# RWKV inverse: a new order of the three queues, one term bank for each half, and TensorE's levels written out

### What does this kernel compute?

```python
def rwkv7_time_mix(p, mu, w0, w2, a0, a2, g2, k_k, k_a, r_k, lnx_w, lnx_b):
    ...
    def step(S, inp):
        r_t, w_t, k_t, v_t, a_t, b_t = inp
        sa = jnp.einsum('bhvk,bhk->bhv', S, a_t)
        S = S * w_t[:, :, None, :] + sa[..., None] * b_t[:, :, None, :] + v_t[..., None] * k_t[:, :, None, :]
        return S, jnp.einsum('bhvk,bhk->bhv', S, r_t)

    S0 = jnp.zeros((B, H, N, N), jnp.float32)
    _, y = lax.scan(step, S0, xs)
    y = jnp.moveaxis(y, 0, 1)
    mean = jnp.mean(y, axis=-1, keepdims=True)
    var = jnp.mean(jnp.square(y - mean), axis=-1, keepdims=True)
    y = ((y - mean) * lax.rsqrt(var + GN_EPS)).reshape(B, T, D_RWKV) * lnx_w + lnx_b
    bonus = jnp.sum(r * k * r_k, axis=-1, keepdims=True) * v
    return (y + bonus.reshape(B, T, D_RWKV)) * g

def nsa_attention(p, pe_k, pe_v, ck1, ck2, cv1, cv2):
    ...
    def compress(z, pe, w1, w2):
        ...
        return jax.nn.gelu(blk @ w1) @ w2

    k_cmp = compress(kc, pe_k, ck1, ck2)
    v_cmp = compress(vc, pe_v, cv1, cv2)
```

### Which lines change?

The calls are the same ones, put in another order on three queues. The eight calls by token stand behind the levels; they use the banks of the joins where they used one pair of banks for all. The term bank of `grow_xt` becomes two banks, one for each half. The compressor stands further ahead, and so do the splits of the first four tiles of the output projection. TensorE's levels 2 to 4 become a loop that joins both halves and then grows both; the waits stand at the calls.

```diff
...
         def two_banks(a, c0, n, z):
             return ps[:, a:a + 2, c0:c0 + n].rearrange("p x (z v) -> p x z v", z=z)
-        JOIN_BANKS, TOKEN_BANKS, TERM_BANK, SA_BANKS, STATE_BANKS, Y_BANKS = (0, 4), 2, 6, 0, 4, 2
+        JOIN_BANKS, TERM_BANKS, TOKEN_BANKS, SA_BANKS, STATE_BANKS, Y_BANKS = (0, 4), (6, 3), 2, 0, 4, 2
         sa, kav = by_token(knew), by_token(r_raw)
         states = f0_flat[:, 0:3 * PAIRS * HD].rearrange("p (c j v) -> p c j v", c=3, j=PAIRS)
...
                                    stop=(n % 2 == 1 and r >= 4), skip_group_check=True)
                 mm.then_inc(S("cmp_block_used"), 1)
-            tokens_made = [0]
             def by_token(bank, lhs, rhs, p):
-                if tokens_made[0] > 0:
-                    pe.wait_ge(S("tokens_kept"), tokens_made[0])
-                tokens_made[0] += 1
                 by_quarter(bank, lhs, rhs, PAIR[p]).then_inc(S("tokens_made"), 1)
             def turn_tokens(bank, src, p):
...
-            def grown(x, m, level):
-                return level
-            def joined(m, level):
-                if level == 1:
-                    pe.wait_ge(S("products_masked"), 6 + 2 * m)
-                else:
-                    pe.wait_ge(S(f"xi_grown_{m}"), level - 1)
+            LAST = LEVELS - 2
+            def joined(m):
                 by_quarter(JOIN_BANKS[m], lambda c, j: wtb[:, c * PAIRS + j, 0:HD],
                            lambda c, j, hs: xi[hs, c * PAIRS + j, :], PAIR[m]).then_inc(S(f"joins_{m}"), 1)
-            def grow_xi(m, level):
-                pe.wait_ge(S(f"join_kept_{m}"), level)
-                if level > 1:
-                    pe.wait_ge(S(f"xt_grown_{m}"), level - 1)
+            def grow_xi(m):
                 by_quarter(JOIN_BANKS[m], lambda c, j: xt[:, c * PAIRS + j, :],
                            lambda c, j, hs: pb[hs, c * PAIRS + j, :], PAIR[m]).then_inc(S(f"xi_terms_{m}"), 1)
-            def grow_xt(m, level):
-                pe.wait_ge(S(f"join_kept_{m}"), level)
-                if m == 0 and level == 1:
-                    pe.wait_ge(S("products_masked"), 8)
-                elif m == 0:
-                    pe.wait_ge(S("xt_grown_1"), level - 1)
-                else:
-                    pe.wait_ge(S("xt_grown_0"), level)
-                if level > 1:
-                    pe.wait_ge(S(f"xt_grown_{m}"), level - 1)
-                by_head(TERM_BANK, lambda c, j: pb[:, c * PAIRS + j, :], lambda c, j, hs: xt[hs, c * PAIRS + j, :],
+            def grow_xt(m):
+                by_head(TERM_BANKS[m], lambda c, j: pb[:, c * PAIRS + j, :], lambda c, j, hs: xt[hs, c * PAIRS + j, :],
                         PAIR[m]).then_inc(S(f"xt_terms_{m}"), 1)
             def bonus(f):
...
                                    pt_cmp.rearrange("p t q -> p (t q)"), start=True, stop=True)
                 mm.then_inc(S("cmp_products"), 1)
...
-            joined(0, 1)
             bonus(0)
-            grow_xi(0, 1)
-            joined(1, 1)
-            grow_xt(0, 1)
+            pe.wait_ge(S("products_masked"), 6)
+            joined(0)
+            hidden(2)
+            pe.wait_ge(S("products_masked"), 8)
+            joined(1)
+            pe.wait_ge(S("join_kept_0"), 1)
+            grow_xi(0)
+            grow_xt(0)
             bonus(1)
-            grow_xi(1, 1)
-            joined(0, 2)
-            grow_xt(1, 1)
-            hidden(2)
-            grow_xi(0, 2)
-            joined(1, 2)
-            grow_xt(0, 2)
             hidden(3)
-            grow_xi(1, 2)
-            joined(0, 3)
-            grow_xt(1, 2)
+            pe.wait_ge(S("join_kept_1"), 1)
+            grow_xi(1)
+            grow_xt(1)
+            cmp_folded()
+            for level in range(2, LEVELS - 1):
+                for m in range(2):
+                    pe.wait_ge(S(f"xi_grown_{m}"), level - 1)
+                    joined(m)
+                for m in range(2):
+                    pe.wait_ge(S(f"xt_grown_{m}"), level - 1)
+                    pe.wait_ge(S(f"join_kept_{m}"), level)
+                    grow_xi(m)
+                    grow_xt(m)
+            pe.wait_ge(S("xi_grown_0"), LAST)
+            joined(0)
+            cmp_compressed()
+            pe.wait_ge(S("xi_grown_1"), LAST)
+            joined(1)
+            pe.wait_ge(S("join_kept_0"), LEVELS - 1)
+            pe.wait_ge(S("xt_grown_0"), LAST)
+            grow_xt(0)
+            value_tokens(JOIN_BANKS[0], 0)
+            pe.wait_ge(S("cmp_scalar"), 3)
             pe.wait_ge(S("bonus_kept"), 2)
-            value_tokens(0)
-            grow_xi(0, 3)
-            joined(1, 3)
-            grow_xt(0, 3)
-            cmp_folded()
-            grow_xi(1, 3)
-            value_tokens(1)
-            joined(0, 4)
-            grow_xt(1, 3)
+            cmp_scores(2, 0)
+            cmp_scores(2, 1)
+            pe.wait_ge(S("join_kept_1"), LEVELS - 1)
+            value_tokens(JOIN_BANKS[1], 1)
+            key_values(JOIN_BANKS[0], 0)
+            pe.wait_ge(S("join_kept_1"), LEVELS - 1)
+            pe.wait_ge(S("xt_grown_1"), LAST)
+            grow_xt(1)
+            pe.wait_ge(S("tokens_kept"), 2)
             pe.wait_ge(S("rk_ready"), 2)
-            turn_tokens(TOKEN_BANKS, bb, 0)
-            grow_xi(0, 4)
-            joined(1, 4)
-            grow_xt(0, 4)
-            turn_tokens(TOKEN_BANKS, bb, 1)
-            grow_xi(1, 4)
-            key_values(0)
-            joined(0, 5)
-            grow_xt(1, 4)
-            cmp_compressed()
-            joined(1, 5)
-            key_values(1)
-            pe.wait_ge(S("join_kept_0"), 5)
-            cmp_scores(0, 0)
-            cmp_scores(0, 1)
-            grow_xt(0, 5)
-            turn_tokens(TOKEN_BANKS, key_raw, 0)
-            grow_xt(1, 5)
+            turn_tokens(JOIN_BANKS[1], bb, 0)
+            pe.wait_ge(S("tokens_kept"), 3)
+            turn_tokens(JOIN_BANKS[0], key_raw, 0)
+            pe.wait_ge(S("xt_grown_1"), LEVELS - 1)
+            pe.wait_ge(S("cmp_vector"), 3)
+            key_values(TOKEN_BANKS, 1)
...
                 pe.wait_ge(S("y_squares"), cp + 1)
                 pe.matmul(ps[:, bank, :], C("head_ones"), ysq, start=True, stop=True).then_inc(S("y_sums"), 1)
+            pe.wait_ge(S("tokens_kept"), 5)
+            pe.wait_ge(S("xt_grown_0"), LEVELS - 1)
+            sa_of(0)
+            state_ahead(0)
             pe.wait_ge(S("tokens_kept"), 6)
-            pe.wait_ge(S("xt_grown_0"), LEVELS - 1)
-            pe.wait_ge(S("cmp_vector"), 3)
-            sa_of(0)
+            turn_tokens(TOKEN_BANKS, bb, 1)
+            cmp_turn()
+            state_after(0)
+            pe.wait_ge(S("tokens_kept"), 7)
             turn_tokens(TOKEN_BANKS, key_raw, 1)
-            pe.wait_ge(S("tokens_kept"), 7)
-            state_ahead(0)
-            state_after(0)
-            cmp_turn()
             from_state(1)
             state_ahead(1)
             sa_of(1)
             pe.wait_ge(S("tokens_kept"), 8)
             outputs((0,))
             state_after(1)
-            pe.wait_ge(S("xt_grown_1"), LEVELS - 1)
+            from_state(2)
             cmp_values(6)
-            from_state(2)
             state_ahead(2)
+            sa_of(2)
             outputs((1,))
-            sa_of(2)
+            state_after(2)
+            from_state(3)
             pe.wait_ge(S("normed"), normed("mixer2", 3))
             out_part(2, 0, 0, 0)
-            state_after(2)
-            out_part(2, 0, 0, 1)
-            from_state(3)
             output_sums(0, 5)
             sa_of(3)
-            out_part(2, 0, 1, 0)
+            out_part(2, 0, 0, 1)
             pe.wait_ge(S("sa_kept"), 4)
             pe.wait_ge(S("y_weighted"), 1)
             outputs((2, 3))
+            out_part(2, 0, 1, 0)
+            output_sums(1, 0)
             out_part(2, 0, 1, 1)
-            output_sums(1, 0)
             out_part(2, 0, 2, 0)
             out_part(2, 0, 2, 1)
             out_part(2, 0, 3, 0)
...
             keep_join(0, 1)
             keep_join(1, 1)
+            act.wait_ge(S("cmp_block_used"), 4)
+            act.activation(hsb.rearrange("p x c -> p (x c)"), ps[:, 7, :], ACT.Copy).then_inc(S("cmp_scalar"), 1)
             keep_join(0, 2)
             keep_join(1, 2)
-            act.wait_ge(S("cmp_block_used"), 4)
-            act.activation(hsb.rearrange("p x c -> p (x c)"), ps[:, 7, :], ACT.Copy).then_inc(S("cmp_scalar"), 1)
-            keep_join(0, 3)
-            keep_tokens(1, TOKEN_BANKS, v_tok, 0)
-            keep_join(1, 3)
-            keep_tokens(2, TOKEN_BANKS, v_tok, 1)
-            keep_join(0, 4)
             act.wait_ge(S("cmp_vector"), 1)
             step(act.activation(gel, gel, ACT.Exp, scale=-GELU))
             step(act.activation(gel, gel, ACT.Ln, bias=C("one")))
             act.activation(gel, gel, ACT.Exp, scale=-1.0).then_inc(S("cmp_scalar"), 1)
-            keep_tokens(3, TOKEN_BANKS, b_tok, 0)
+            keep_join(0, 3)
+            keep_join(1, 3)
+            split_hi(T_OUT2)
```

(87 more changed lines are left out.)

### What did one profiled run look like?

The page is one execution under the profiler, slowest core; times in us unless marked ns, Lnnn a source line. Parts: engine busy times, 40 slices in busy tenths (PEclk is TensorE's granted clock), DMA queues, the critical chain, the costliest instruction groups (busy, mean ns, idle before and its releaser), DMA issues.

```text
span 727.6 us, 15431 instructions
## 1 busy us (share of the span) xinstructions
PE 699.5 (96%) x6106; PEld 607.7 (84%) x6106; DVE 523.9 (72%) x957; ACT 417.7 (57%) x738; POOL 15.7 (2%) x23
## 2 busy tenths in 40 slices
PE   6999999999999999998999999887999999999996
PEld 5877877988888888888888887776988888888886
DVE  4574557677999995457667995546779989995456
ACT  5555556675666665337887664233676666665342
POOL 0000000110000000000100000000020000000000
PEclk9999999999999999999999999989999999999998
DMA  6631331446765455443443333300535555555531
GB/s 237 218 138 59 116 116 59 174 133 226 276 233 207 173 190 215 173 174 117 174 150 133 125 117 118 120 4 23 204 125 203 202 174 193 207 176 180 206 135 58
DMA packets 16738, 113.78 MB, mean 156 GB/s; under 512 B 2000, under 2 KB 2128, under 8 KB 3632
## 3 DMA queue, kind: packets, MB, share of 16 engines
q1 hardware_dynamic: 15984, 109.22, 42.5%
q0 software_dynamic: 704, 3.85, 1.6%
HBM read 112.01 MB, written 1.05 MB: 155 GB/s over the span
## 4 chain that ended last, share of the span: by engine, by line
PE 80%; DVE 8%; ACT 5%; issue 3%; DMA 3%; DVEq 0%; SPq 0%; ACTq 0%
PE ps L622 20%; PE ps L624 10%; PE ps L684 9%; PE ps L597 7%; PE ps L599 6%; PE ps L598 6%; PE ps L686 4%; DMA ring<-in_weights 2%; PE ps L1019 2%; ACT w_hi L1563 2%; DVE w_lo L2048 2%; PE ps L1006 2%; PE ps L1087 1%; DVE acts L2250 1%; PE ps L1099 1%
## 5 line engine op out<-in xcount | busy, mean ns | idle before, releaser
L2048 DVE TENSOR_TENSOR w_lo<-ring,w_hi 128x1024 fp32r<-128x1024 f32 x193 | 235.5, 1222 | 91.4 <-ACT w_hi L1563 89.9
L1563 ACT ACTIVATE w_hi<-ring 128x1024 fp32r<-128x1024 f32 x193 | 203.2, 1055 | 107.7 <-PE ps L686 51.7
L622 PE MATMUL ps<-acts,w_hi 128*128 128x512 f32 x704 | 246.6, 393 | 1.0 <-ACT act_in L1716 0.8
L624 PE MATMUL ps<-acts,w_lo 128*128 128x256 f32 x704 | 197.4, 280 | 0.0
L622 PEld LDWEIGHTS ps<-acts,w_hi 128*128 128x128 f32 x704 | 132.2, 188 | 31.8 <-DVE acts L2250 1.9
L597 PE MATMUL ps<-acts,w_hi 128*128 128x256 f32 (+1 forms) x456 | 136.5, 299 | 2.8 <-DVE acts L2634 1.9
L624 PEld LDWEIGHTS ps<-acts,w_lo 128*128 128x128 f32 x704 | 132.3, 188 | 0.1
L599 PE MATMUL ps<-acts,w_lo 128*128 128x256 f32 (+1 forms) x456 | 129.4, 284 | 0.0
L598 PE MATMUL ps<-acts,w_hi 128*128 128x256 f32 (+1 forms) x456 | 129.2, 283 | 0.0
L597 PEld LDWEIGHTS ps<-acts,w_hi 128*128 128x128 f32 x456 | 85.8, 188 | 14.3 <-issue 9.0
L684 PE MATMUL ps<-hid,w_hi 128*128 (+1 forms) x272 | 94.4, 391 | 0.0
(11 more groups left out here) (389 smaller groups left out, 943.0 us busy)
## 6 DMA issues: line engine op xcount, KB each, us to landing
ring<-in_weights SPq DMA_DIRECT2D x101, 1024.0 KB, 4.7
res<-in_xT SPq DMA_DIRECT2D x2, 544.0 KB, 4.1
ring<-in_weights SPq DMA_DIRECT2D x2, 512.0 KB, 5.6
cst<-in_consts POOLq DMA_DIRECT2D x1, 1024.0 KB, 5.3
out_features<-yT SPq DMA_DIRECT2D x4, 256.0 KB, 2.2
cst<-in_consts POOLq DMA_DIRECT2D x1, 945.5 KB, 4.9
vec<-in_vecs POOLq DMA_DIRECT2D x1, 677.0 KB, 4.2
cst<-in_consts POOLq DMA_DIRECT2D x1, 656.0 KB, 10.0
```

The costliest lines, as they stand in the source:

```text
L622: pe.matmul(ps[:, bank, :].rearrange("p (x t) -> p x t", x=2), w_hi[:, slot, k, :], acts[:, :, at, 0:SEQ], start=(k == 0), stop=(k == KT - ...
L624: return pe.matmul(ps[:, bank, 0:SEQ], w_lo[:, slot, k, :], act_hi[:, at, 0:SEQ], start=False, stop=(k == KT - 1), skip_group_check=True)
L1563: act.activation(w_hi[:, t % SLOTS].rearrange("p k c -> p (k c)"), ring[:, b % RING, half].rearrange("p k c -> p (k c)"), ACT.Copy)\
L2048: dve.tensor_tensor(w_lo[:, t % SLOTS].rearrange("p k c -> p (k c)"), ring[:, b % RING, half].rearrange("p k c -> p (k c)"), w_hi[:, t % S ...
```

### How fast was the old version?

| what | value |
|---|---|
| median of three runs | 728.54 us |
| the profiled execution, its own time | 729.65 us |
| its span in the profile | 727.6 us |
| granted TensorE clock, mean | 0.993 |
| PE busy | 699.5 us (96%) |
| DVE busy | 523.9 us (72%) |
| ACT busy | 417.7 us (57%) |
| chain of work that ended last: PE / DVE / ACT / issue / DMA | 80 / 8 / 5 / 3 / 3% |

### What was predicted before the run?

PE was taken to set the pace from 503.1 us on, so earlier gains pass through: -6.6 (levels) + 1 (stretch behind) - 0.5 (output split), about -6 us from 728.5, gives 722.5 us, range 717.5 to 728.5 us.

### What happened to the run time?

Run time went down by 0.84%.

The changed kernel took 722.45 us (median of six runs, 722.02 to 725.13), the kernel before 728.75 us beside it: a ratio of 0.9916, 95% interval 0.9896 to 0.9935, so about 6.1 us less by the ratio. The profiled execution took 722.12 us, with a span of 720.1 us against 727.6. Of the busy times PE fell from 699.5 to 695.8 us; DVE and ACT kept theirs within 1.1 us.

What follows compares the result with a forecast made beforehand.

Steps and rivals of the forecast that it cites:

- the change acts ahead of the output projection and passes to the end whole: Between 449.0 and 503.1 us: time won or lost there passes on nearly whole, as PE is then busy 22.25 of 22.40 us.
- the gaps in the levels came from the term bank that the two halves shared: In the levels: 6.3 us of PE gaps, the longest from waiting on the shared bank; some 2 us of gaps should remain.
- the five groups of calls by token leave the levels and shorten them: In the levels: five groups, about 0.55 us each, move behind, leaving 24.6 us of PE work; stretch 27 us, 6.6 less.
- the stretch behind the levels would cost 1 us more, at a low clock: The 8.80 us after the levels gets the five groups: about 8 us at full clock, 11 to 12 at half; 10 taken.
- one output split fewer in VectorE's chain would give 0.5 us: In the last 11.70 us, where PE is busy 7.92: one output split leaves VectorE's chain, about 0.5 us less.
- the way to slower that the prediction named: PE drops to half clock within the emptier levels: 12 us more, kernel near 734 us; chance of slower overall 0.12.

### Why the time came out as predicted, and by which steps

The predicted 722.5 us met the measured 722.45, and 6 us of gain met 6.1. But the steps don't all stand. The levels in which the inverse grows gave 1.3 us less than predicted, and the stretch behind them came out 1.4 us better: two errors cancelled, and that part of the hit is luck.

- **That the change acts ahead of the output projection and passes to the end whole: right.** What follows the output parts takes 201.0 us before and after.
- **That the gaps in the levels came from the term bank that the two halves shared: wrong.** With one bank put back in the changed kernel, and the waits for it, the kernel took 723.05 us and kept the whole gain (ratio 0.9916 with it, 0.9916 with two). The trace of the kernel before gives the gaps of 1.40, 0.96 and 1.27 us as "issue", which is time without a wait. All three lie in the middle of a call, and from each to the next PE runs 127 matmuls or twice that.
- **That the five groups of calls by token leave the levels and shorten them: right, and the main cause.** To the end of the last join, 27 us were predicted and 27.4 measured. Cut there, the old kernel took 32.7 us and not the 33.6 that the prediction started from, so 5.3 us were won and not 6.6. But the groups were priced at 0.55 us of PE each, with the freed gaps as a separate gain of some 4 us. The levels run by the number of PE's instructions: 31.3 ns for each matmul record before, 30.8 after. 128 fewer records make 128 x 31 ns = 4.0 of the 4.5 us that the levels lost up to the compressor's scores. With five calls put back among the levels in a kernel otherwise like the changed one with a single term bank, 4.4 of the 6.1 us were lost again.
- **That the stretch behind the levels would cost 1 us more, at a low clock: wrong in sign.** From the last join to the first `sa_of` it took 8.1 us, not the predicted 10, with the clock at 1.00; the old kernel took 8.5 us between the same calls. From the scores to the turn it fell from 10.3 to 8.0 us although its records rose from 218 to 291. Some 1.4 us of that is the clock: with wide matmuls added to the old levels it stayed at 1.00 there, and this stretch took 8.8 to 8.9 us.
- **That one output split fewer in VectorE's chain would give 0.5 us: the gain is there, but not shown to come from the split.** From the first `sa_of` to the end of the output parts it was 1.1 us (36.4 to 35.3 us). From the compressor's turn to the first output part the changed kernel took 11.6 us. With the calls by token moved alone, and the splits late, it took 11.1 us, and with a single term bank in the changed kernel 11.0 us, so the early splits show no gain there. What the trace shows is PE's wait for VectorE at the first output part, which fell from 1.86 to 0.65 us: two calls of the state chain now stand ahead of it, and the output parts without them take 21.7 instead of 23.5 us.

That PE is paced by blocks of instructions is read from the traces, and no run changes the number of instructions alone. The evidence is threefold. The gaps lie inside calls, 127 or 128 matmul records or a multiple of that apart, in the old order and the new. In the changed kernel three of them end 2.3 to 2.7 us after a 16 KB transfer on the instruction queue, and they recur at its pace. And four wide matmuls put into the changed levels, which kept PE busy 2.2 us more in few instructions, left their 29.5 us as they were; the kernel took 723.53 us. The Trainium skill, "Runtime: NRT & Kernel Launch", section "Instruction fetch mechanics", says that a sequencer is refilled in blocks of 16 KiB, 256 instructions, by its own DMA queue. The trace agrees: 127 matmuls and as many weight loads lie between two gaps, with one transfer for each such block, about 3.7 us. The page also calls the cost of a block's boundary mostly hidden. Here it isn't where the block is made of 64x64 matmuls, with 0.34 to 1.40 us of idle PE at a boundary.

The calls by token alone, moved behind otherwise old levels, gave 2.6 us. In that kernel the clock fell to 0.52 within the levels, the way to slower that the prediction named; just before, between 460 and 465 us, PE had been busy for 2.52 us. That stretch held a gap of 2.48 us, where the old kernel has its 1.40. A likely reason, not shown, is where the last two `hidden` calls of the compressor stand: in the changed kernel they start 6.1 to 6.5 us earlier. They release the next loads of weights, and in the old order these fill the DMA queues just when PE's instructions are fetched. The DMA view from 460 to 465 us, before:

```profile
q1 hardware_dynamic: 210, 1.59, 86.4%
```

and after:

```profile
q1 hardware_dynamic: 6, 0.04, 1.9%
```

That can't explain every gap: the 1.27 us of the old kernel stand at a time without weight transfers. No run moved the `hidden` calls alone. With five calls by token put back 1.7 us of the gain remained, and the output parts, 1.8 us shorter there too, are as large as that; how it divides among the state calls, the early splits and the order of the levels stays open.

### What carries over to other kernels?

Where a stretch is made of tiny matmuls, count its instructions before its busy time: a gap in the middle of a call that waits for nothing is no dependence, and no bank or buffer will close it. Count the records from one such gap to the next: the same number each time points to the supply of instructions. Such a stretch gets shorter when calls leave it for a place where another engine sets the pace, and matmuls that are wide but few can ride in its gaps. A total that comes out right does not confirm its steps: one run with the supposed cause put back showed that the second bank had no part in it.

### What did the runs show of the hardware?

- A stream of 64x64 fp32 matmuls was held to about 31 ns a record in stretches of 30 us, with PE idle for 0.34 to 0.63 us about every 3.7 us, though no semaphore was waited for. These gaps stand 127 or 128 matmul records apart, wherever in a call that falls.
- At one place, between two records of the same call, PE stood idle for 1.40 us with weight transfers on the DMA queues at 86% share, and for 2.48 us in a kernel with 75%, so the share alone doesn't set the length. That instruction transfers share the DMA engines with bulk loads may be the reason, but no run shows it: gaps of 1.27 us, and of 1.38 us with five calls put back, stood with no weight transfer near.
- The granted clock fell to half behind old levels, and did not in that place when five or nine wide matmuls ran in the levels. With five it fell later instead, to 0.88 and 0.78 between 500 and 510 us, and the output parts took 24.9 us instead of 23.5.
